# Two-head score products over zero-padded keys, one block-diagonal product for the 16 meta keys, and the meta values projected last

### Which function is being tuned?

```python
proj = rms_norm(h) @ w_in           # q_a 512, k_a 128, v_a 128, q_r, k_r, v_r, gate 512 each
# attention: 8 heads of 64, 2 key/value heads (4 query heads share one), window of two 64-token chunks + meta keys
scores = einsum(q_norm, k_norm) * 64 ** -0.5 - slope * dist     # masked, plus a sink logit per head
attn = head_rms(softmax(scores) @ v_a)
# retention: 4 heads of 128; the same as att = (q_r k_r^T) * decay, ret = att @ v_r over all earlier keys,
# the 16 meta keys among them
ret = group_norm(ret) * silu(gate)
h = h + concat([attn, ret]) @ w_out
h = h + moe(rms_norm(h))            # top 4 of 32 experts: 1024 -> 2 x 1024 -> 1024, clamped SwiGLU
```

### What does the change do?

- Scores: the keys of each key/value head are stored twice with zeros, once with the upper and once with the lower 64 partitions zero (`kz`, zeroed by GpSimd, written by VectorE in four pieces). One matmul over 128 rows then gives the scores of two heads side by side, 288 columns for t = 0 and 512 for t = 1: 8 matmuls in place of 16, one between every four QR matmuls.
- Retention: the meta values are kept as a block-diagonal matrix `vrm` of 128 x 512 (zeroed by GpSimd, four blocks written by ScalarE). One matmul for each t gives the meta part of all four heads in place of eight 16-row matmuls of 128 columns. PSUM banks hold one t each in place of two heads each; the order of the products is t first, then heads; VectorE's group statistics follow that order.
- The meta rows of VR are projected in one block after both VR chunks, and both chunks' slots are given free only then. `oT` lies in the room of `kz`.

The diff's core:

```diff
-        vrm = m.take(P, RD)
         vr = m.take(P, NT, 512)
...
-        kaT = m.take(P, KV_HEADS, KEYS)
+        kz = m.take(P, 2 * KV_HEADS, KEYS)
...
-        oT = m.take(P, 512)
...
-        kam = vrm[0:64, 0:HD]
+        kam = krT.rearrange("p a b -> p (a b)")[0:64, P:P + HD]
+        vrm = qaT.rearrange("p a b -> p (a b)")[:, 0:RH * RD].rearrange("p (a b) -> p a b", a=RH)
...
-        osq = kaT.rearrange("p a b -> p (a b)")[:, 0:512]
+        osq = kz.rearrange("p a b -> p (a b)")[:, 0:512]
+        oT = kz.rearrange("p a b -> p (a b)")[:, 512:1024]
...
         def ret_bank(t, hd):
 
-            c0 = (2 * (hd % 2) + t) * RD
-            return bank[hd // 2][:, c0:c0 + RD]
+            return bank[t][:, hd * RD:(hd + 1) * RD]
...
             pool.wait_ge(ones_set, 1)
+            G.memset(kz[64:P, 0:2 * KV_HEADS:2, :], 0.0).then_inc(kz_zero, 1)
+            pool.wait_ge(kz_zero, 1)
+            G.memset(kz[0:64, 1:2 * KV_HEADS:2, :], 0.0).then_inc(kz_zero, 1)
+            pool.wait_ge(kz_zero, 2)
             done = [0]
...
+            pool.wait_ge(score_ps, HEADS)
+            G.memset(vrm, 0.0).then_inc(vrm_zero, 1)
+            pool.wait_ge(vrm_zero, 1)
             power(ssa[:], *[mv[:, 2 * RH * t + 1:2 * RH * (t + 1):2] for t in range(NT)], ssa[:],
                   *[sso[:, t:t + 1] for t in range(NT)])
...
                         last = S.activation(vam[:, j * HD:(j + 1) * HD], bank[4][r0:r0 + META, 0:HD], ACT.Copy,
                                             scale=ssx[0:META, 2:3])
                 elif g == VR:
-                    last = S.activation(vrm, bank[4][:, 0:RD], ACT.Copy, scale=ssx2[:, 2:3])
+                    act.wait_ge(vrm_zero, 1)
+                    for j in range(RH):
+                        js = slice(32 * j, 32 * j + 32)
+                        last = S.activation(vrm[js, j, :], bank[4][js, 0:RD], ACT.Copy, scale=ssx2[js, 2:3])
                 last.then_inc(proj_sb, 1)
 
             def take_turned(g, dst, banks):
...
             V.tensor_scalar(knm.rearrange("p (a b) -> p a b", a=2), kam.unsqueeze(1).broadcast_to([64, 2, HD]),
                             ssk[0:64, 4:5], None, ALU.mult).then_inc(kn_ready, 1)
 
-            dve.wait_ge(qkT_ps, 1)
-            V.tensor_scalar(kaT[:, :, META:KEYS], bank[5][:].rearrange("p (a b) -> p a b", a=2),
-                            tab("g_k"), None, ALU.mult).then_inc(qkT_sb, 1)
-            dve.wait_ge(qkT_ps, 2)
-            V.tensor_scalar(kaT[:, :, 0:META], bank[6][:, 0:64].rearrange("p (a b) -> p a b", a=2)[:, :, 0:META],
-                            tab("g_k"), None, ALU.mult).then_inc(qkT_sb, 1)
+            for i in range(2):
+                r = slice(64 * i, 64 * i + 64)
+                dve.wait_ge(qkT_ps, 1)
+                V.tensor_scalar(kz[r, i:2 * KV_HEADS:2, META:KEYS], bank[5][r, :].rearrange("p (a b) -> p a b", a=2),
+                                tab("g_k")[r], None, ALU.mult).then_inc(qkT_sb, 1)
+                dve.wait_ge(qkT_ps, 2)
+                V.tensor_scalar(kz[r, i:2 * KV_HEADS:2, 0:META], bank[6][r, 0:64].rearrange("p (a b) -> p a b", a=2)[:, :, 0:META],
...
                 nk = (KEYS0, KEYS1)[t]
                 for hd in range(HEADS):
                     i = t * HEADS + hd
-                    dve.wait_ge(score_ps, i + 1)
-                    V.scalar_tensor_tensor(prob[t][:, hd, :], dist[t], slope[:, hd:hd + 1], bank[5 + (i + 1) % 3][:, 0:nk],
+                    dve.wait_ge(score_ps, i // 2 + 1)
+                    V.scalar_tensor_tensor(prob[t][:, hd, :], dist[t], slope[:, hd:hd + 1],
+                                           bank[5 + (i // 2) % 3][:, (hd % 2) * nk:(hd % 2 + 1) * nk],
                                            ALU.mult, ALU.add).then_inc(score_sb, 1)
                 dve.wait_ge(score_sb, HEADS * (t + 1))
                 link(V.tensor_reduce(mx[t], prob[t], X, ALU.max))
...
                 times_decay(hd)
             normaliser(1)
 
-            def group_stats(hd):
-                dve.wait_ge(ret_ps, 2 * (hd // 2) + 2)
-                for t in range(NT):
+            def group_stats(t):
+                dve.wait_ge(ret_ps, t + 1)
+                for hd in range(RH):
                     o = 2 * (RH * t + hd)
                     link(V.bn_stats(stats[:], ret_bank(t, hd)))
                     link(V.bn_aggr(mv[:, o:o + 2], stats[:]))
+                V.tensor_scalar(mv[:, 2 * RH * t + 1:2 * RH * (t + 1):2], mv[:, 2 * RH * t + 1:2 * RH * (t + 1):2],
+                                ssx2[:, t:t + 1], EPS, ALU.mult, ALU.add).then_inc(var_ready, 1)
+                var[0] += 1
 
             def take_mixT(t, q):
 
...
-                group_stats(hd)
             for t in range(NT):
-                V.tensor_scalar(mv[:, 2 * RH * t + 1:2 * RH * (t + 1):2], mv[:, 2 * RH * t + 1:2 * RH * (t + 1):2],
-                                ssx2[:, t:t + 1], EPS, ALU.mult, ALU.add).then_inc(var_ready, 1)
...
+                        ins = project_left(k, rhs, q)
                 chunk[0] += 1
-                ins.then_inc(chunk_used, 1)
+                if g != VR:
+                    ins.then_inc(chunk_used, 1)
+
+            def project_left(k, rhs, q):
+
+                for j in range(4):
+                    ins = T.matmul(bank[4][32 * j:32 * j + 32, 0:q], xT[:, k, 0:32], rhs[:, j * q:(j + 1) * q],
+                                   start=(k == 0), stop=(k == KT - 1))
+                return ins
+
+            def project_left_values():
+
+                pe.wait_ge(bank4_read, 2)
+                for c in range(2):
+                    src = slot(pre_slot(chunk[0] - 2 + c))
+                    for kk in range(4):
+                        ins = project_left(4 * c + kk, src[:, kk * 512:(kk + 1) * 512], 128)
+                    ins.then_inc(chunk_used, 1)
 
             def project_turned(g, banks, beside=None):
 
...
                     ins = T.transpose(dst[:, j * w:(j + 1) * w], src, ident if ids is None else ids[j])
                 return ins
 
-            def score(t, hd):
-
-                i = t * HEADS + hd
+            def score(t, b):
+
+                i = t * HEADS // 2 + b
                 if i >= 3:
-                    pe.wait_ge(score_sb, i - 2)
+                    pe.wait_ge(score_sb, 2 * (i - 2))
                 c0, c1 = ((0, KEYS0), (META, KEYS))[t]
-                r0 = HD * (hd % 2)
-                T.matmul(bank[5 + (i + 1) % 3][:, 0:c1 - c0], qaT[r0:r0 + HD, hd // 2, t * P:(t + 1) * P],
-                         kaT[r0:r0 + HD, hd // 4, c0:c1], start=True, stop=True).then_inc(score_ps, 1)
+                g = b // 2
+                T.matmul(bank[5 + i % 3][:, 0:2 * (c1 - c0)], qaT[:, b, t * P:(t + 1) * P],
+                         kz[:, 2 * g:2 * g + 2, c0:c1], start=True, stop=True).then_inc(score_ps, 1)
 
             def transpose_probs(t, q, half):
 
...
                 T.matmul(b[:, 0:KEYS], krT[:, hd, tok(0)], qrT[:, hd, :], start=True, stop=True)
                 T.matmul(b[:, KEYS:KEYS + P], krT[:, hd, tok(1)], qrT[:, hd, tok(1)], start=True, stop=True).then_inc(att_ps, 1)
 
-            def retain(hd):
-
-                pe.wait_ge(att_sb, hd + 2)
-                if hd:
-                    pe.wait_ge(ret_ps, hd)
-                vs, b, rows = slice(hd * RD, (hd + 1) * RD), attT[hd], slice(32 * hd, 32 * hd + META)
-                for t in range(NT):
-                    o = ret_bank(t, hd)
-                    T.matmul(o, tok_q(attm[rows, :], t), vrm[rows, :], start=True, stop=False)
-                    ins = T.matmul(o, tok_q(b, t), vr[:, 0, vs], start=False, stop=(t == 0))
-                T.matmul(ret_bank(1, hd), b[:, KEYS:KEYS + P], vr[:, 1, vs], start=False, stop=True).then_inc(ret_ps, 1)
+            def retain_left(t):
+
+                if t == 0:
+                    pe.wait_ge(att_sb, RH + 1)
+                T.matmul(bank[t][:], tok_q(attm, t), vrm, start=True, stop=False)
+
+            def retain(t, hd):
+
+                vs, b = slice(hd * RD, (hd + 1) * RD), attT[hd]
+                ins = T.matmul(ret_bank(t, hd), tok_q(b, t), vr[:, 0, vs], start=False, stop=(t == 0 and hd == RH - 1))
+                if t:
+                    ins = T.matmul(ret_bank(1, hd), b[:, KEYS:KEYS + P], vr[:, 1, vs], start=False, stop=(hd == RH - 1))
+                if hd == RH - 1:
+                    ins.then_inc(ret_ps, 1)
 
             js = [slice(j * P, (j + 1) * P) for j in range(8)]
             project(KV)
...
-                pe.wait_ge(qkT_sb, (2, 1)[t])
+                pe.wait_ge(qkT_sb, (4, 3)[t])
                 transposes(bank[(6, 5)[t]], [nat_q[:, t, js[j]] for j in range(4)]).then_inc(qkT_ps, 1)
 
-            def first_scores(i):
+            def beside_queries(i):
                 if i == 2:
-                    pe.wait_ge(qkT_sb, 4)
+                    pe.wait_ge(kz_zero, 2)
+                    pe.wait_ge(qkT_sb, 6)
                     pe.wait_ge(bank4_read, 1)
-                if i >= 2:
```

(55 more changed lines are left out.)

### Where does the old version spend its time?

How to read it: one execution, slowest core, us unless ns; L and a number is a source line. 1 busy time by engine, 2 the same in 40 slices (tenths; PEclk the granted TensorE clock), 3 DMA queues, 4 the chain that set the end, 5 groups by cost and what they waited for, 6 DMA issues and landing times.

```text
span 1107.9 us, 13511 instructions
## 1 busy us (share of the span) xinstructions
PE 1022.7 (92%) x5135; PEld 388.8 (35%) x5135; DVE 284.0 (26%) x620; ACT 107.8 (10%) x217; POOL 30.2 (3%) x28
## 2 busy tenths in 40 slices
PE   7999999999999999999999999999999999999987
PEld 4754445333333332332323333333322333233322
DVE  2241353332222222222122221222222221222213
ACT  2022211100000100000000000000000000000000
POOL 1510100000000000000000000000000000000000
PEclk9999998999999999999999999999999999999999
DMA  9952275999999999999999999999999999999996
GB/s 304 389 234 77 76 319 196 423 421 421 421 421 422 422 422 422 422 422 422 421 422 422 423 422 422 421 422 422 423 422 422 421 422 423 422 422 421 421 423 268
DMA packets 65031, 425.44 MB, mean 384 GB/s; under 512 B 6864, under 2 KB 7888, under 8 KB 15760
## 3 DMA queue, kind: packets, MB, share of 16 engines
q1 hardware_dynamic: 65008, 425.13, 93.4%
HBM read 424.06 MB, written 1.05 MB: 384 GB/s over the span
## 4 chain that ended last, share of the span: by engine, by line
PE 48%; DMA 32%; SPq 17%; issue 1%; DVE 1%; ACT 0%; POOLq 0%; DVEq 0%
DMA ring<-in_w_down 29%; PE bank L1363 19%; SPq L405 10%; PE bank L1386 7%; SPq L414 7%; PE bank L1041 5%; PE bank L1332 3%; PE bank L1065 3%; PE bank L1244 3%; PE bank L1325 2%; DMA ring<-in_w_gate_up 2%; PE bank L1356 1%; PE bank L1376 1%; PE bank L1083 1%; PE bank L1337 1%
## 5 line engine op out<-in xcount | busy, mean ns | idle before, releaser
L1363 PE MATMUL bank<-ring,area 128*64 128x512 f32 x2048 | 458.8, 596 | 13.0 <-DMA ring<-in_w_gate_up 13.0
L1386 PE MATMUL bank<-ring,area 128*64 128x512 f32 x1024 | 242.3, 601 | 51.3 <-DMA ring<-in_w_down 51.3
L1363 PEld LDWEIGHTS bank<-ring,area 128*64 128x64 f32 x2048 | 136.6, 136 | 294.3 <-issue 222.8
L952 DVE TENSOR_TENSOR h<-h,bank 128x512 f32<-128x512 f32 x128 | 81.9, 681 | 261.9 <-PE bank L1332 261.9
L1386 PEld LDWEIGHTS bank<-ring,area 128*64 128x64 f32 x1024 | 66.4, 136 | 223.7 <-issue 116.7
L938 DVE TENSOR_SCALAR area<-bank 128x512 f32<-128x512 f32 x32 | 22.1, 691 | 218.8 <-PE bank L1363 218.8
L906 DVE TENSOR_TENSOR area<-bank,table 128x512 f32<-128x512 f32 x32 | 22.1, 691 | 218.0 <-PE bank L1325 218.0
L1332 PE MATMUL bank<-area 64*128 64x512 f32 x256 | 72.0, 640 | 0.8 <-ACT area L634 0.8
L1041 PE MATMUL bank<-ring,xT 128*128 128x512 f32 (+1 forms) x128 | 56.1, 574 | 7.3 <-DMA ring<-in_w_in 6.7
L1325 PEld LDWEIGHTS bank<-area 128*128 128x128 bf16 x792 | 45.4, 99 | 27.5 <-issue 26.0
L1325 PE MATMUL bank<-area 128*128 128x128 bf16 x792 | 51.2, 222 | 1.4 <-DVE area L891 1.4
(11 more groups left out here) (166 smaller groups left out, 387.2 us busy)
## 6 DMA issues: line engine op xcount, KB each, us to landing
ring<-in_w_gate_up SPq DMA_DIRECT2D x256, 1024.0 KB, 26.6
ring<-in_w_down SPq DMA_DIRECT2D x127, 1024.0 KB, 26.5
ring<-in_w_in SPq DMA_DIRECT2D x10, 1024.0 KB, 15.8
ring<-in_w_out SPq DMA_DIRECT2D x4, 1024.0 KB, 15.4
ring<-in_mixer_table SPq DMA_DIRECT2D x1, 1136.0 KB, 19.0
xT<-in_xT SPq DMA_DIRECT2D x2, 544.0 KB, 4.9
ring<-in_w_in SPq DMA_DIRECT2D x2, 512.0 KB, 5.9
h<-in_x SPq DMA_DIRECT2D x1, 1024.0 KB, 9.5
```

What stands on the lines that cost most here:

```text
L952: V.tensor_tensor(o, o, bank[b + j][:], ALU.add).then_inc(add_sb, 1)
L1363: ins = T.matmul(bank[f][CAP * j:CAP * (j + 1), :], lhs, src[:, c0:c0 + 512], start=False, stop=(k == KT - 1))
L1386: ins = T.matmul(o[CAP * j:CAP * (j + 1), :], lhs, src[:, i * D + j * 512:i * D + (j + 1) * 512], start=(c == 0 and i == 0), stop=(c == 3 ...
```

### How long did it take before?

| what | before |
|---|---|
| median of 3 runs | 1109.95 us |
| profiled execution: its own time, span | 1109.74 us, 1107.9 us |
| TensorE matmul busy in the span | 1022.7 us (92%) |
| VectorE, ScalarE, GpSimd busy | 284.0, 107.8, 30.2 us |
| DMA moved, mean rate | 425.44 MB, 384 GB/s |
| DMA rate in 60 to 80, 80 to 100, 120 to 140, 200 to 300 us | 229, 54, 52, 420 to 422 GB/s |
| DMA rate from 169 to 178 us | 0 GB/s |
| longest wait of SyncE for a slot (for the first gate/up matmuls of the experts) | 18.1 us |
| granted TensorE clock (1.00 = 2.4 GHz), 0 to 160 us, 166 to 169, 169 to 175, 181 to 300 us | 1.00, 0.57, 0.50, 1.00 |
| SyncE waits for slots in 100 to 200 us | on TensorE matmuls only |

### What did the forecast say?

TensorE's own sequence ahead of the first expert was taken as the bound. Scores -4.8, retention -3.1, meta values +0.3 and ScalarE's copies +1.1 sum to -6.5 us, so 1103.5 us, range 1101 to 1107.3.

### Did it help?

Faster: a run takes 0.85% less time than it did.

The changed kernel takes 1100.88 us (median of 4 runs, 1100.43 to 1101.64), the kernel before in the same comparison 1110.18 us (4 runs): 9.3 us less, a ratio of 0.9915 with a 95% interval of 0.9903 to 0.9927. The interval reaches from 8.1 to 10.8 us. The profiled execution took 1100.67 us, its span is 1098.7 us.

The account below looks back on a forecast made before the run.

Parts of the forecast that it names:

- What bounds the kernel: Ahead of the first expert: TensorE's own sequence bounds; each microsecond by which that expert starts earlier comes off the end.
- Scores: QR to VR: eight full-row scores cost 5.4 us, 6.5 with the last wait, in place of 11.3; saving 4.8 us.
- The wait for VectorE's last read: End of QR: the wait for VectorE's last score, now two of 479 ns, takes 1.1 us in place of 0.66.
- Retention: Retention's meta part: two 512-column and twelve 128-column products take 4.4 us in place of 7.5; saving 3.1 us.
- The wait for ScalarE: Before the attention's value products: ScalarE's four small copies for one make them wait, costing about 1.1 us.
- The meta rows: VR: eight blocks of 0.36 us only move; standing together their weight loads hide worse, estimated cost 0.3 us.
- The way to slower: Gate stage: the new wait drops TensorE's clock to 0.50, some 16 us of matmuls double, about 1119 us; slower 0.05.

### Why was the prediction right in direction and too small?

The main cause of the 9.3 us is that TensorE's sequence ahead of the output projection is 9.4 us shorter (5.1 in the stage of the retention queries and scores, QR; 2.1 in that of the retention values, VR; 2.25 in that of the gates, GR), and little of it is given back behind: the kernel's end comes 9.2 us earlier. The forecast had the first and the last of these three, and missed the middle one. It put a cost of 0.3 us where 2.1 were saved; these 2.4 us are nearly all of the difference between the 1103.5 us forecast and the 1100.88 us measured.

- **What bounds the kernel (right).** The forecast said that TensorE's own sequence sets when the experts start, and that every microsecond there comes off the end. The output projection starts 9.27 us earlier after the change (120.17 against 129.44 us) and the span ends 9.2 us earlier. With one part undone at a time, the changed kernel took 2.2, 1.2 and 4.6 us more where the stages had grown by 2.15, 2.25 and 5.1 us. The spread comes from behind. From the output projection to the first expert the seven traced kernels took 48.2 to 49.0 us, which goes with the length of TensorE's stretch at the low clock there (last section), and from there to the end 929.0 to 930.5 us, with the same instructions. One execution's totals are thus good to about 1 us, the stretches inside the mixer to 0.1 us.
- **Scores (right, 4.8 us forecast, 5.1 measured).** The columns are as many as before, 3200, at 1.68 ns each (0.86 us for 512), so one matmul over 128 rows half of which are zeros costs no more than its columns. But a 64-row score of 144 columns took 0.44 us, 0.20 more than its columns, and slowed the two QR matmuls behind it from 0.92 to 1.11 us. A full-row one of 288 columns takes 0.48 us and slows nothing: four QR matmuls between two scores take 1.83 us, 0.458 each. In the stage the scores themselves became 2.7 us shorter and the QR matmuls between them 2.7, less 0.4 for the last wait. The forecast had these as one lump, the stage less the time of its 32 products alone, and so never had to say which of them was slow. The wait for VectorE's last read grew to 1.05 us, as forecast (1.1). With one head per matmul put back alone, the stage grew to 26.19 us and the kernel took 1105.48 us. The Trainium skill, "TensorEngine Tiling (Array Packing)", section "Key Properties", says that a change of tiling mode, other than a move to another tile, drains TensorE. The trace agrees in that a change between 64 and 128 rows costs some 0.2 us on the way in and 0.2 us on the way back; a drain as such no row shows.
- **Retention (right, 3.1 us forecast, 3.1 measured).** From the value products to the output projection the time fell from 27.74 to 24.65 us. Two full-row products over a block-diagonal matrix of which three quarters are zeros have the same 1024 columns as eight products of 16 rows, and take 1.7 us in place of 3.3, and nothing behind them is slowed (0.22 us for a 128-column product; it was 0.42 behind a 16-row one). With the 16-row products put back alone, the gates' stage took 29.65 us in place of 27.40 and the kernel 1102.09 us.
- **The wait for ScalarE (right, 1.1 us forecast, 0.9 measured).** The value products start 2.75 us after the meta block's end in place of 1.91. With the single copy put back they start after 1.92 us again. The four copies are the cause and not the place of the meta rows: with the rows back beside each slice and the four copies kept, they start 2.74 us behind.
- **The meta rows (the step that failed).** The meta rows of VR are projected in one block of small matmuls for each of eight slices. The forecast said that the eight blocks "only move" and that their weight loads hide worse when they stand together, a cost of 0.3 us that it worked out from no row. They save 2.1 us. It took 0.36 us as what a block costs anywhere, and looked only at the block. Both parts of that were wrong. Packed, the eight blocks take 1.93 us, 0.24 for each slice. And each block had charged its neighbour: the four 272-column retention products behind a block took 0.66 us and now 0.46 (0.8 us), two runs of transposes began with one of 0.21 us in place of 0.11 (0.2), and a full slice of VR behind a block took 1.91 us in place of 1.72 (0.2). With 0.95 us from the blocks themselves that makes the 2.1. Putting the blocks back beside each slice in the changed kernel cost 2.2 us, moving them alone in the kernel before saved 2.4 us, and with two blocks in place of one, half of the rows standing in the middle of the stage, the stage grew by only 0.33 us. The rows of before held the sign: 0.66 us for a 272-column product beside 0.46 for the same number of columns in KR.
- **What a change of shape costs (the weight loads hide worse at each change, not in the block).** Between full-width matmuls the load of the next weights starts up to 0.42 us ahead of its own matmul; behind a change of shape the two start together. What each instruction paid there is close to the mean time of one of its loads: 0.20 us for the 64-row score (load 0.184), 0.19 for the 16-row product (0.182), 0.12 for a block of the meta rows (0.108), 0.20 for a full-width product behind one of them (0.190), 0.10 for a transpose behind a block (0.090). That the charge is one load left unhidden is read from these pairs; no run took the load away. Few columns alone don't bring it: the same transposes, which load 16 columns, take 0.11 us behind a full-width matmul.
- **The way to slower (did not come in the changed kernel, and did in one variant).** The forecast feared that the new wait would drop TensorE's clock in the gate stage. In the changed kernel's trace GR's second slice takes 1.91 us, as before. In the variant with two meta blocks the granted clock fell to 0.50 (1.2 GHz) from about 97.8 to 101.2 us, behind the same wait, and that slice took 3.61 us. It cost 1.7 us, a tenth of the price forecast. Three other traced kernels had the same wait and kept 1.00; that variant ran once, and why the clock fell there is open.

Open: what in the expert stage moves by up to 1.5 us from one traced kernel to the next, and what sets whether the low clock ahead of the first expert lasts 10.2 or 13.7 us. Nothing was run to tell either.

### What carries over to other kernels?

A matmul on part of TensorE's rows or on one of its column groups, between full-width ones, has two prices here: its own, with 0.1 to 0.2 us above its columns, and the 0.1 to 0.2 us that it puts on the instruction behind it. Look for the same shape's time elsewhere in the trace before calling a moved block free. Where rows can be padded with zeros so that several narrow products become one over all 128 rows with the same columns in sum, only the switches go away, and that is the gain, as with the scores and the block-diagonal product here. What can't be padded is best packed into one block. Padding can bring work of its own: the block-diagonal matrix took four copies in place of one, and here that gave back 0.9 us. Padding wasn't the only way for the scores, and the other wasn't tried: where the kernel before had two 64-row scores on different halves of the rows back to back (144 and 256 columns), the pair took 0.63 us, no more than a 256-column one alone.

### What did the runs show of the hardware?

The stretch at the low clock in the router stage did not keep its place or length. The windows of the kernel before (columns as in the windows above: width, busy us of PE, PEld, DVE, ACT and POOL, granted clock, DMA share, GB/s):

```profile
164.00:166.00 2.00, 1.09 (x8) 0.86 (x8) 2.00 (x3) 1.05 (x1) 0.00 (x0) 1.00 1.03 430
166.00:168.00 2.00, 1.64 (x8) 1.64 (x8) 1.86 (x10) 0.00 (x0) 0.00 (x0) 0.60 0.78 328
...
176.00:178.00 2.00, 1.51 (x12) 0.71 (x12) 0.77 (x4) 0.61 (x2) 0.00 (x0) 0.84 0.00 0
```

And the changed kernel:

```profile
154.00:156.00 2.00, 0.64 (x3) 0.64 (x4) 1.45 (x2) 1.32 (x2) 0.52 (x1) 0.80 1.01 426
156.00:158.00 2.00, 2.00 (x11) 1.67 (x9) 1.76 (x4) 0.38 (x1) 0.00 (x0) 0.50 1.01 426
...
168.00:170.00 2.00, 1.82 (x10) 0.78 (x12) 0.69 (x1) 1.45 (x2) 0.00 (x0) 0.78 0.01 4
```

A window's mean tells when the clock changed. Before, it fell 37 us after the output projection's start (at 166.4 us) and came back at 176.6, after 10.2 us; in the changed kernel it fell 35 us after that start (at 155.2 us) and came back at 168.9, after 13.7 us, with the same instructions in the stage. All seven traced kernels show one of these two lengths. With 13.6 to 13.7 us at the low clock (three kernels) the output projection's start and the first expert lie 48.91 to 49.04 us apart, with 10.2 us (four kernels, the one before among them) 48.24 to 48.48. So the 0.47 us that this stretch lost with the change goes with the longer time at the low clock; the variants have the same stage and fall on both sides. The 3.5 us more at the low clock cost only 0.6 us. That fits the chain of waits, though no run tested it: between 161 and 178 us of the kernel before, TensorE's pieces are 7.4 of 16.9 us, and the rest is mainly VectorE's small steps and the waits between them.

The Trainium skill, "TensorE: Matmul & The Clock Gate", section "What's actually happening", says that the half rate is the default and that recent activity of TensorE releases it. The trace agrees in that in both kernels the fall came behind stretches in which TensorE was busy for 0.64 to 1.09 of 2 us. A pause didn't always bring it: of the four traced kernels in which TensorE stood for 0.9 us in the gate stage, one fell to 0.50 behind it and three kept 1.00.
